# Differential attention heads spread among the latent ones, tail steps placed behind the maxima, first queries loaded by GpSimd

## The chip, the cores and the metric

The kernel runs on one core of one Trainium2 chip. A core has TensorE (PE, matrix multiplications; PEld is its weight load), VectorE (DVE), ScalarE (ACT), GpSimd (POOL) and SyncE (SP, which here issues most of the DMAs). They run side by side and wait for each other through semaphores. The metric is the device time of one execution in microseconds (us), median of three.

## The reference, cut to what matters

One transformer block in f32 on 1024 tokens of width 1024: a modulated RMS norm, one joint input projection, attention by 8 latent heads (MLA, query and key width 96, value width 64) and 4 differential heads (each two softmaxes over width 64, value width 128), an output projection, and then a top-4-of-32 expert layer. The differential head is what matters here:

```python
sc = jnp.einsum('bhcqd,bhckd->bhcqk', qb, k).astype(jnp.float32) * scale
sc = jnp.where(_chunk_causal_mask(blk, s), sc, -jnp.inf)
p = jax.nn.softmax(sc, axis=-1)
w = (p[:, :, 0] - lam * p[:, :, 1]).astype(v.dtype)
return jnp.einsum('bhqk,bhkd->bhqd', w, v)
```

Its result is normalised per head (`o_diff = rms_norm(o_diff, g_subln, ...)`) before the output projection. A query tile of 128 rows, tile t, reads the keys of blocks 0 to t (128 keys each), with a mask in the last one. After attention each tile goes through `x + gt1 * mix`, a second RMS norm and the router, whose choice of four experts per token decides where the expert layer finds its rows.

## The kernel before, in words

The kernel has three stages: a projection stage (a loop over the eight tiles that leaves keys and values in SBUF and writes the queries of each tile to DRAM scratch, `q_scr` and `dq_scr`), the attention stage, and the expert stage. Projection is one `nc.Block()` of the program, attention and experts are the next one; all engines meet between the two. Only the attention stage and its edges are touched.

**Super-blocks.** The query tiles are taken in five super-blocks, `SUPERS = ((3,), (4, 2), (5, 1), (6, 0), (7,))`. In a pair such as (4, 2) the two tiles share each instruction group, so that every super-block but the first has eight key blocks per head (5 + 3), and the first has four.

**Units and items.** A unit is one head (0 to 7 latent, `HM` = 8 to 11 differential) in one super-block, 12 a super-block. A latent unit has one item (a set of scores), a differential unit two. Up to two items are in PSUM (`scores_of(n, ...)`: item n uses half n % 2 of four banks). `UNITS` sets the order of the units.

**Steps.** `attention_plan()` writes out one list of steps, and TensorE, ScalarE, VectorE and GpSimd each walk it in order, each doing its own part of a step:
- `S`: scores of an item on TensorE (L1150 latent, L1163 a differential pair at once), then a mask memset and the maximum on VectorE (L1506, L1508), then the exponential on ScalarE (L1382). A differential pair waits until all exponentials before it are through, as it takes both halves of the score banks.
- `W`: VectorE sums the two exponentials of a differential head, e1 + f * e2 (L1517 to L1523, the sum itself L1520).
- `T`: TensorE turns (transposes) the exponentials or the sum into PSUM banks 4 and 5, four key blocks a group (L1176). VectorE evacuates bank 4 (L1538), ScalarE bank 5 (L1394). A group waits until the bank's last group is evacuated (`group_bank`).
- `PV`: TensorE multiplies the turned weights by v into bank 6 (L1188 latent, L1191 differential), VectorE scales and stores the result (L1547).

The **tail** of a tile (all that follows its attention) is spread among the units of the next super-block: `sq` (squares of the differential heads' results, L1554 and L1555 on VectorE, with a power of -1/2 on GpSimd), `headnorm` (L1560), `oT` (turn of the result through banks 4 and 5, L1128), `mix0` and `mix1` (output projection by halves into bank 7, L1214; VectorE adds the residual, L1586, and for `mix1` waits for ScalarE's square of the row, L1412), `norm` (L1592), `xT` (turn again, L1128), `router` (L1226; top 4 on VectorE, L1595 to L1603), `rank` (L1236) and `slots` (L1622 to L1629; GpSimd then scatters the table's entries, L1049). Bank 7 has one user at a time (`misc`). The tables `alone`, `first`, `second`, `early` and `heads` say at which unit of the next super-block each tail step stands.

**The gate.** `gate(0)` and `gate(1)` make the row of output gates by all partitions (ones times a diagonal, L1231). VectorE builds the diagonal in eight steps (L1607) when it comes to `gate(0)`. After the evacuation of `gate(1)` GpSimd multiplies `wout` by it, eight operations of 128 x 1024 (L1039), which must be done before the first `mix0`.

**Order around the stage's start.** SP is the last to leave the projection block: it waits until the scratch of tile 7 is stored. In the next block it loads the queries of the first super-block (L966, L967), then `wout`, `wr`, `br` and the first rows of x. TensorE's first scores wait for the queries (`s_q`). GpSimd's last work in the projection block is a square root by tile.

## Time and profile before

| | us |
|---|---|
| median of three runs | 2512.83 (2512.7 to 2515.2) |
| profiled execution | 2514.09 |
| its span, first to last instruction | 2512.3 |
| TensorE busy | 2355.2 |
| VectorE busy | 921.3 |
| ScalarE busy | 479.5 |
| GpSimd busy | 242.5 |
| granted TensorE clock, mean | 0.971 |

The projection stage ends at 392, attention and its last tail run to about 917, the expert stage fills the rest. The busy time of an engine is what its instructions cover; register, branch, semaphore and DMA-issuing instructions do not count. The granted clock is 1.00 at 2.4 GHz and 0.50 at 1.2 GHz; a stretch's figure is the mean. In a timeline each row is an instruction or a run of like ones: start, length, engine, line of the kernel, operation, and in brackets how long the engine had been idle before it and who released it.

### The profile page before, as it was taken

To read this page: it belongs to the slowest core of one execution; us is meant where nothing else is said; L and a number is where in the kernel's file an instruction comes from. 1 tells how busy PE (TensorE), PEld (TensorE's weight loads), DVE (VectorE), ACT (ScalarE), POOL (GpSimd) and SP (SyncE) were. 2 spreads that over 40 slices of the span, in tenths; PEclk is the share of its full clock that TensorE was granted. 3 is DMA by queue.
4 is the path that set the end of the run, shared out by engine and by line. 5 is a ranking of instruction groups with operands and counts; after the bars stand their busy time and mean duration, and the time that the engine had idled before them with its cause. 6 is when DMAs were issued, how large, how long until landed. Compare 5 with 4: busy or idle time off the path is not lost.

```text
span 2512.3 us, 32543 instructions
## 1 busy us (share of the span) xinstructions
PE 2355.2 (94%) x12232; PEld 1702.0 (68%) x12232; DVE 921.3 (37%) x2479; ACT 479.5 (19%) x1218; POOL 242.5 (10%) x276
## 2 busy tenths in 40 slices
PE   6999996889899869999999999999999999999993
PEld 3555553565665559999999999999954444444441
DVE  4555554674765432222222222222222222222222
ACT  1121212343333111111111111111111111111112
POOL 0000001110110110000100101111010101000001
PEclk9999998899999979999999999999999999999997
DMA  9222224010110078667777788788899999999984
GB/s 363 82 79 74 73 79 136 1 47 35 38 62 26 18 260 297 238 234 245 256 258 255 257 269 280 267 280 289 294 335 355 356 350 362 353 354 352 357 302 150
DMA packets 276419, 547.52 MB, mean 218 GB/s; under 512 B 11518, under 2 KB 45908, under 8 KB 274364
## 3 DMA queue, kind: packets, MB, share of 16 engines
q1 hardware_dynamic: 261888, 507.48, 56.9%
q0 software_dynamic: 13104, 37.64, 6.3%
q8 instruction: 89, 1.46, 0.2%
q10 hardware_dynamic: 1292, 0.57, 0.1%
q14 instruction: 46, 0.38, 0.0%
HBM read 506.48 MB, written 39.17 MB: 217 GB/s over the span
## 4 chain that ended last, share of the span: by engine, by line
PE 62%; DMA 1%; issue 0%; POOL 0%; DVE 0%; SPq 0%; POOLq 0%; DVEq 0%
PE scores L1280 23%; PE scores L1321 16%; PE bank L1298 11%; PE bank L1341 8%; PE scores L1253 2%; PE bank L1264 1%; PE bank L1312 1%; DMA arena<-in_g_final_dram 0%; DMA x_acc<-arena 0%; POOL arena L1112 0%; DVE arena L1742 0%; DMA arena<-x_hat,arena 0%; SPq L1024 0%; POOLq L849 0%; DVEq L948 0%
## 5 line engine op out<-in xcount | busy, mean ns | idle before, releaser
L1280 PE MATMUL scores<-arena 128*128 128x136 f32 (+10 forms) x4352 | 573.9, 293 | 0.0
L1280 PEld LDWEIGHTS scores<-arena 128*128 128x128 f32 x4352 | 570.3, 196 | 0.0
L1321 PE MATMUL scores<-arena 128*128 128x512 f32 x960 | 420.5, 592 | 0.0
L1321 PEld LDWEIGHTS scores<-arena 128*128 128x128 f32 x960 | 179.2, 189 | 215.8 <-issue 215.8
L1298 PE MATMUL bank<-arena 128*128 128x136 f32 (+10 forms) x2176 | 291.4, 292 | 0.0
L1298 PEld LDWEIGHTS bank<-arena 128*128 128x128 f32 x2176 | 285.1, 189 | 0.0
L1341 PE MATMUL bank<-arena 128*128 128x512 f32 x480 | 213.7, 593 | 0.0
L1707 DVE TENSOR_SCALAR arena<-scores,arena 128x136 f32<-128x136 f32 (+10 forms) x136 | 51.2, 376 | 405.0 <-PE scores L1280 405.0
L497 PE MATMUL scores<-arena 128*128 128x512 f32 (+2 forms) x512 | 185.9, 524 | 3.8 <-ACT arena L564 3.8
L1441 ACT ACTIVATE arena<-arena 128x136 f32<-128x136 f32 (+10 forms) x136 | 45.0, 331 | 583.3 <-DVE arena L1707 583.3
L497 PEld LDWEIGHTS scores<-arena 128*128 128x128 f32 x512 | 97.5, 192 | 86.5 <-issue 57.7
L1341 PEld LDWEIGHTS bank<-arena 128*128 128x128 f32 x480 | 87.7, 190 | 93.5 <-issue 90.2
L1677 DVE TENSOR_TENSOR arena<-scores,arena 128x512 f32<-128x512 f32 x60 | 41.5, 692 | 298.6 <-PE scores L1321 298.6
L1720 DVE TENSOR_SCALAR arena<-bank,arena 128x136 f32<-128x136 f32 (+10 forms) x136 | 59.3, 436 | 248.7 <-PE bank L1298 248.7
L1382 ACT ACTIVATE arena<-scores,arena 128x512 f32<-128x512 f32 (+7 forms) x128 | 93.9, 737 | 227.9 <-DVE arena L1508 227.6
L1069 POOL DMA_INDIRECT x_acc<-arena x49 | 76.9, 1569 | 570.3 <-issue 471.9
L1062 POOL DMA_INDIRECT arena<-x_hat,arena x50 | 48.6, 972 | 847.5 <-PE scores L1253 831.4
L1424 ACT ACTIVATE arena<-scores,arena 128x128 f32<-128x128 f32 (+11 forms) x264 | 101.6, 470 | 122.4 <-PE scores L1253 122.4
L1214 PE MATMUL bank<-arena 128*128 128x512 f32 x256 | 119.1, 617 | 4.2 <-DVE arena L1586 2.4
L1456 ACT ACTIVATE arena<-arena 128x256 f32<-128x256 f32 x60 | 25.0, 417 | 499.3 <-DVE arena L1679 499.3
L1508 DVE TENSOR_REDUCE arena<-scores 128x1 f32<-128x512 f32 (+7 forms) x128 | 97.0, 758 | 4.4
L1214 PEld LDWEIGHTS bank<-arena 128*128 128x128 f32 x256 | 48.6, 196 | 62.3 <-issue 55.0
(264 smaller groups left out, 2193.5 us busy)
## 6 DMA issues: line engine op xcount, KB each, us to landing
arena<-in_w_gate_up_dram SPq DMA_DIRECT2D x128, 2048.0 KB, 9.0
arena<-in_w_down_dram SPq DMA_DIRECT2D x64, 2048.0 KB, 9.0
arena<-in_w_ada_dram SPq DMA_DIRECT2D x33, 512.0 KB, 3.8
arena<-in_b_gate_up_dram SPq DMA_DIRECT2D x15, 1024.0 KB, 9.8
arena<-in_x_dram SPq DMA_DIRECT2D x17, 512.0 KB, 3.8
arena<-in_w_ada_dram SPq DMA_DIRECT2D x4, 2048.0 KB, 18.6
arena<-in_b_down_dram SPq DMA_DIRECT2D x15, 512.0 KB, 12.5
arena<-in_w_in_dram SPq DMA_DIRECT2D x3, 2048.0 KB, 21.6
```

Source lines behind the costliest of these rows:

```text
L497: m = pe.matmul(bank[b][:, 0:n], hT[:, k, :], win[:, k, lo:lo + n], start=(k == 0), stop=(k == KD - 1))
L1069: pool.indirect_dma_start(x_acc, bass.IndirectOffsetOnAxis(ap=idx[0:rows_, at_, b, 0:1], axis=0), y[0:rows_, b, :], None, compute_op=ALU.a ...
L1214: m = pe.matmul(b[:, :], oT[:, k, :], wout[:, k, h * 512:(h + 1) * 512], start=(k == chunks[0]), stop=(k == chunks[-1]))
L1280: m = pe.matmul(bank[j % 4][:, half * 256:half * 256 + n], w_slot[j // JP][:, k, lo:lo + 255:2], xT[:, k, 0:n], start=(k == 0), stop=(k == ...
L1298: m = pe.matmul(bank[4 + m_ % 2][:, 0:n], w_slot[NJ + m_ // MP][:, k, lo:lo + P], actT[:, k, 0:n], start=(k == 0), stop=(k == KD - 1))
L1321: m = pe.matmul(bank[q][:, :], xT[:, k, 0:P], w_slot[q][:, k, :], start=(k == 0), stop=(k == KD - 1))
L1341: m = pe.matmul(bank[4 + q][:, :], actT[:, k, 0:P], w_slot[NJ + q][:, k, :], start=(k == 0), stop=(k == KD - 1))
L1382: m = act.activation(exps_of(n, b0 * P, (b0 + kb) * P), scores_of(n, b0 * P, (b0 + kb) * P), ACT.Exp, bias=nmax[:, c_:c_ + 1], scale=1.0, ...
L1424: m = act.activation(xT[:, k, 0:n], bank[g][:, kk * CAP:kk * CAP + n], ACT.Identity, bias=sh2[:, k:k + 1], scale=a2[:, k:k + 1])
L1508: m = v.tensor_reduce(nmax[:, c_:c_ + 1], scores_of(n, b0 * P, hi), AX_X, ALU.max, negate=True)
L1707: v.tensor_scalar(gate_t[:, 0:n], b[:, 0:n], bc[:, 0, j:j + 1], LIMIT, ALU.add, ALU.min).then_inc(s_gate, 1)
L1720: v.tensor_scalar(yT[:, m_, 0:n], bank[4 + m_ % 2][:, 0:n], bc[:, 2, m_:m_ + 1], gt2[:, m_:m_ + 1], ALU.add, ALU.mult).then_inc(s_yev, 1)
```

## The change

1. The order of the units. Before, one latent head followed each differential one, and the last four latent heads came in a row; now two latent heads follow each differential one. The fifth super-block keeps the old order.
2. In front of a differential head's turn stands the `PV` of the unit before it, which stood behind the turn ("sum in front of turn": the sum has that product as cover).
3. `sq` and `headnorm` of a tile move to the end of its super-block and into the first units of the next (`late`), except in the last; `oT` of a tile that is alone moves one unit back.
4. ScalarE and VectorE walk `vector_plan(steps)`: a tail step is held back until the next `T`, `PV` or turning step, so behind the maxima (and exponentials) of the scores that come next. A second step of bank 7 lets the held ones go first. TensorE and GpSimd keep the list itself.
5. The eight diagonal steps of the gate stand ahead of the first maxima.
6. The queries of the first super-block are loaded by GpSimd at the end of the projection block, into the same place, once the last up-projections are through (they read the weights that lie there) and tile 3 is stored. They have a semaphore of their own, `s_qf`.

To make 6 possible the names of the attention stage's tiles are carved before the projection block instead of behind it, at the same addresses; the whole block of code moves in the text of the diff, unchanged but for GpSimd's lines, and is left out below. An unused semaphore goes.

```diff
-UNITS = (HM, 0, HM + 1, 1, HM + 2, 2, HM + 3, 3, 4, 5, 6, 7)
+SPREAD = (HM, 0, 1, HM + 1, 2, 3, HM + 2, 4, 5, HM + 3, 6, 7)
+LAST = (HM, 0, HM + 1, 1, HM + 2, 2, HM + 3, 3, 4, 5, 6, 7)
+def units_of(s):
+
+    return LAST if s == NS - 1 else SPREAD
...
-    alone = ((1, "oT"), (3, "mix0"), (4, "mix1"), (6, "norm"), (7, "xT"), (8, "router"), (9, "rank"), (11, "slots"))
+    alone = ((2, "oT"), (3, "mix0"), (4, "mix1"), (6, "norm"), (7, "xT"), (8, "router"), (9, "rank"), (11, "slots"))
...
-    heads = ((8, "sq", 0), (9, "headnorm", 0), (9, "sq", 1), (10, "headnorm", 1))
+    heads = ((8, "sq", 0), (9, "headnorm", 0))
+    late = ((11, 0, "sq", 0), (0, 1, "headnorm", 0), (1, 1, "sq", 1), (2, 1, "headnorm", 1))
...
+        if n and u >= HM:
+            put("PV", *units[n - 1])
         put("T", s, u)
-        if n:
+        if n and u < HM:
             put("PV", *units[n - 1])
...
-        for when, kind, part in heads:
-            if when == at and part < len(SUPERS[s]):
-                put(kind, ORDER.index(SUPERS[s][part]), 0)
+        if s == NS - 1:
+            for when, kind, part in heads:
+                if when == at:
+                    put(kind, ORDER.index(SUPERS[s][part]), 0)
+        for when, back, kind, part in late:
+            if when == at and s >= back and s - back < NS - 1 and part < len(SUPERS[s - back]):
+                put(kind, ORDER.index(SUPERS[s - back][part]), 0)
...
+TAILS = ("gate", *MIXES, "norm", "router", "rank", "slots", "sq", "headnorm")
+BANKED = ("gate", *MIXES, "router", "rank")
+
+def vector_plan(steps):
+
+    plan, held = [], []
+    for step in steps:
+        if step[0] in TAILS:
+            if step[0] in BANKED and any(kind in BANKED for kind, *_ in held):
+                plan += held
+                held = []
+            held.append(step)
+            continue
+        if step[0] in ("T", "PV", *TURNS):
+            plan += held
+            held = []
+        plan.append(step)
+    return plan + held
...
+                pool.wait_ge(ev["up1"], now(NT - 1))
+                pool.wait_ge(ev["uq1"], now(NT - 1))
+                pool.wait_ge(ev["stored"], now(SUPERS[0][0]))
+                for part, t, _, _ in parts_of(0):
+                    pool.dma_start(qTb[0:QK, part].rearrange("p h n -> p (h n)"), q_scr[t, 0:QK]).then_inc(s_qf, 16)
+                    pool.dma_start(dqTb[:, part].rearrange("p h n -> p (h n)"), dq_scr[t]).then_inc(s_qf, 16)
...
-                        if n % 16 == 0:
+                        if n == 0:
+                            pe.wait_ge(s_qf, 32 * len(SUPERS[0]))
+                        elif n % 16 == 0:
                             pe.wait_ge(s_q[i % 2], queries(i))
...
-                for kind, i, u, g0 in steps:
+                for kind, i, u, g0 in vector_plan(steps):
...
+                for k in range(KD):
+                    v.tensor_scalar(o_sb[:, 1, 0, k * P:(k + 1) * P], ident, mods[:, 16 + k:17 + k], None, ALU.mult).then_inc(s_gt1, 1)
```

On TensorE a round of the middle super-blocks now reads, for the second differential head of the third one: scores of head 9 (a pair), turn of 1, product of 0, [mix], scores of 2 and 3, product of 1, turn of 9, [mix], turn of 2, product of 9, scores of head 10. Before it read: scores of 9, turn of 0, product of 8, scores of 1, turn of 9, product of 0, scores of 10, with the tail steps among them. On VectorE the order of the first round of that super-block is now: maxima of head 8, evacuation of the turn of 7, W of 8, maxima of 0 and 1, `sq` and `slots` of tiles of the super-block before and the one before that, product of 7 stored, evacuation of the turn of 8, `headnorm`, evacuation of the turn of 0.

## Rows read from the trace of the kernel before

**Rows 1.** Page, part 1: engine, busy us (share of the span), instructions.
```profile
PE 2355.2 (94%) x12232; PEld 1702.0 (68%) x12232; DVE 921.3 (37%) x2479; ACT 479.5 (19%) x1218; POOL 242.5 (10%) x276
```

**Rows 2.** Windows, one per super-block: engine busy us (instructions), granted clock, DMA share, GB/s.
```profile
402.26:455.47 53.21, 38.10 (x161) 23.37 (x161) 34.61 (x84) 14.88 (x37) 19.98 (x9) 0.78 0.35 115
455.47:539.86 84.39, 77.92 (x432) 54.12 (x431) 54.04 (x146) 33.28 (x88) 2.52 (x3) 0.92 0.11 35
539.86:645.54 105.68, 95.13 (x521) 66.65 (x520) 64.24 (x179) 37.34 (x100) 11.31 (x13) 0.97 0.14 43
645.54:747.87 102.33, 91.98 (x522) 64.30 (x521) 64.53 (x183) 37.35 (x100) 11.02 (x12) 1.00 0.11 38
747.87:881.49 133.62, 117.17 (x570) 73.73 (x569) 66.91 (x170) 36.48 (x75) 14.35 (x16) 0.96 0.07 24
```

**Rows 3.** Timeline around the attention start: start us, us, engine, operation, [idle before].
```profile
384.62 4.12 PE L536 MATMUL bank<-arena 128*128 128x384 f32 x12
...
390.97 1.08 PE L557 MATMUL scores<-arena 128*96 128x128 f32 x8 [0.48 <-DVE arena L654]
...
396.69 0.35 SPq L966 DMA_DIRECT2D arena<-q_scr  x1
...
396.70 0.24 POOL L1034 IOTA arena<- 128x128 f32 x1 [24.77 <-POOLq L373]
...
402.27 2.08 PE L1163 MATMUL scores<-arena 64*128 64x512 f32 x4 [10.21 <-DMA arena<-dq_scr]
```

**Rows 4.** Source line of GpSimd's table loads: issue ns min/median/max; landing us.
```profile
L1058 POOL DMA_DIRECT2D arena<-table x5: 743/792/1359, 904.0 to 996.0; - x5
DMA to landing us min/median/max: 2.2/4.0/7.5
```

**Rows 5.** Timeline, first super-block, four key blocks.
```profile
404.58 0.69 DVE L1508 TENSOR_REDUCE arena<-scores 128x1 f32<-128x512 f32 x1
...
405.31 0.69 ACT L1382 ACTIVATE arena<-scores,arena 128x512 f32<-128x512 f32 x1 [12.58 <-DVE arena L1508]
...
407.42 0.75 DVE L1520 SCALAR_TENSOR_TENSOR arena<-arena 128x512 f32<-128x512 f32 x1
...
445.95 1.02 PE L1150 MATMUL scores<-arena 96*128 96x512 f32 x2
```

**Rows 6.** Timeline, first super-block: gate and GpSimd's products.
```profile
425.05 2.01 PE L1231 MATMUL bank<-arena 128*128 128x512 f32 x2 [4.15 <-DVE arena L1607]
...
431.80 18.96 POOL L1039 TENSOR_TENSOR arena<-arena 128x1024 f32<-128x1024 f32 x8 [34.76 <-DVE arena L1610]
...
434.79 1.69 DVE L1518 SCALAR_TENSOR_TENSOR arena<-arena 128x1 f32<-128x1 f32 x1
...
439.36 1.12 PE L1176 MATMUL bank<-arena 128*128 128x128 f32 x4 [3.60 <-DVE arena L1520]
```

**Rows 7.** Timeline, third super-block, eight key blocks.
```profile
542.09 0.96 DVE L1508 TENSOR_REDUCE arena<-scores 128x1 f32<-128x768 f32 x1
...
545.16 1.99 PE L1150 MATMUL scores<-arena 96*128 96x512 f32 x6 [0.55 <-ACT arena L1382]
...
547.28 1.42 DVE L1520 SCALAR_TENSOR_TENSOR arena<-arena 128x768 f32<-128x768 f32 x2
...
548.75 1.09 PE L1176 MATMUL bank<-arena 128*128 128x128 f32 x8 [1.60 <-DVE arena L1520]
...
549.68 1.90 PE L1188 MATMUL bank<-arena 128*128 128x64 f32 x16
...
553.29 2.00 PE L1163 MATMUL scores<-arena 64*128 64x512 f32 x12 [1.72 <-ACT arena L1382]
...
559.68 0.63 PE L1128 MATMUL bank<-arena 128*128 128x128 f32 x4 [1.58 <-DVE arena L1538]
```

**Rows 8.** Timeline: a tail pass on VectorE; scores under a lower granted clock.
```profile
836.66 0.69 DVE L1555 TENSOR_REDUCE arena<-arena 128x4 f32<-128x512 f32 x1
...
561.26 3.20 PE L1150 MATMUL scores<-arena 96*128 96x512 f32 x6
```

More of the change, by code:

```diff
@@ L357, in hybrid_block @@
         junk = carve(arena, dqk_at, QR)[0]
+        at = work
+        wout, at = carve(arena, at, KD, D)
+        pbuf, at = carve(arena, at, 4, D)
+        pT, at = carve(arena, at, 2, KD, P)
+        qTb, at = carve(arena, at, 4, HM, P)
+        dqTb, at = carve(arena, at, 4, HD, P)
+        oT, at = carve(arena, at, KD, P)
+        xb, at = carve(arena, at, 2, D)
+        xh, at = carve(arena, at, D)
+        h2T, at = carve(arena, at, KD, P)
+        wr, at = carve(arena, at, KD, NE)
+        br, at = carve(arena, at, NE)
+        nmax, at = carve(arena, at, 16)
+        sums, at = carve(arena, at, 16)
+        inv, at = carve(arena, at, 8)
+        fac, at = carve(arena, at, 8)
+        st2, at = carve(arena, at, 16)
+        lg, at = carve(arena, at, NE)
+        v8, at = carve(arena, at, 8)
+        i8, at = carve(arena, at, 8)
+        i8f, at = carve(arena, at, TOPK)
+        hot, at = carve(arena, at, TOPK, NE)
+        chosen, at = carve(arena, at, NE)
+        earlier, at = carve(arena, at, NE)
+        slot_f, at = carve(arena, at, NE)
+        w4, at = carve(arena, at, 8)
+        s4f, at = carve(arena, at, TOPK)
+        slots, at = carve(arena, at, 2, TOPK)
+        entry, at = carve(arena, at, 2, TOPK, 2)
+        sq, at = carve(arena, at, HD, P)
+        assert at <= route_at, (at, route_at)
+        o_sb, at = carve(arena, ARENA - 4 * D, 2, 2, D)
+        assert 4 * D <= (NW - in_kv) * SLOT
+        i8 = i8.bitcast(U32)
+        slots = slots.bitcast(I32)
+        entry_i, entry_f = entry.bitcast(I32), entry
+        s_q = [sem("s_q0"), sem("s_q1")]
+        s_qf = sem("s_qf")
         names = ("pKV pQ pDQ pDK pDV tKV tQ up0 up1 uq0 uq1 tDQ tDK tK0 tK1 tN0 tN1 "
@@ L867, in queries @@
         def queries(s):
-            return sum(32 * len(SUPERS[q]) for q in range(s % 2, s + 1, 2))
+            return sum(32 * len(SUPERS[q]) for q in range(s % 2, s + 1, 2) if q)
         def o_of(j):
@@ L964, in _ @@
                         sp.wait_ge(s_scores, 16 * (s - 1))
[L965 to L967 removed]
+                    if s:
+                        for part, t, _, _ in parts_of(s):
+                            sp.dma_start(qTb[0:QK, s % 2 * 2 + part].rearrange("p h n -> p (h n)"), q_scr[t, 0:QK]).then_inc(s_q[s % 2], 16)
+                            sp.dma_start(dqTb[:, s % 2 * 2 + part].rearrange("p h n -> p (h n)"), dq_scr[t]).then_inc(s_q[s % 2], 16)
                     if s == 0:
@@ L1496, in inverse @@
                     return inv[:, U % 4 * 2:U % 4 * 2 + np_]
-                for kind, i, u, g0 in steps:
+                for kind, i, u, g0 in vector_plan(steps):
                     if kind == "S":
@@ L1604, in _ @@
                     elif kind == "gate":
-                        if i == 0:
-                            for k in range(KD):
-                                v.tensor_scalar(o_sb[:, 1, 0, k * P:(k + 1) * P], ident, mods[:, 16 + k:17 + k], None,
-                                                ALU.mult).then_inc(s_gt1, 1)
                         v.wait_ge(s_m7, misc_of[kind, i] + 1)
```

65 lines of the change are left out of this document (14 added, 51 removed).

## The prediction, made before the changed kernel was run

> **What bounds the kernel now.** I read the page first: TensorE is busy 94% of the span and heads the chain of waits [rows 1], so only its waits and its slow stretches can be won. Next came the windows, one for each of the five super-blocks of the attention stage, which is the only stage the change touches [rows 2]. First column less second is TensorE's waiting: 15.1, 6.5, 10.6, 10.4 and 16.5 us, 59 in all. The granted clock is the second loss: it is 1.2 or 2.4 GHz, so a mean of 0.78 over 53.2 us is 23.4 us at the lower one. The same six score multiplications took 3.20 us at the lower clock [rows 8] and 1.99 at the higher [rows 7]. Third came the timeline of single waits. Three places stand out.
>
> At the stage's start TensorE ends the projections at 392.05 and begins the first scores at 402.27, after 10.21 us for the query load that SP issued at 396.69 [rows 3]. In the first super-block it waits 4.15 us for VectorE's eight gate products and 3.60 us for a weighted sum (W) that ran beside GpSimd's 18.96 us of products [rows 6]. From the third on it waits 1.60 for W, 1.72 for an exponential and 1.58 for an evacuation, small waits that recur [rows 7].
>
> **Start: queries by GpSimd.** Its three waits are over when the last q up-projection ends, 384.62 + 4.12 = 388.74 [rows 3]; tile 3 was stored long before. GpSimd is idle then (24.77 us of idle end at 396.70). Two issues at 0.74 to 1.36 and a landing 2.2 to 7.5 us after the issue, 4.0 in the middle [rows 4], give 391 to 399, with 395 taken; these rows are of 2 KB loads, the new ones are 384 and 256 KB. The next block of the program opens at 396.7 for other reasons (SP waits for tile 7's store), so scores start at 396.85 instead of 402.27: -5.4 us. The late end, 399, leaves -3.2; if the loads were served only after the block opened, nothing is gained. No queue suffers: SP loses two issues in front of w_out, GpSimd has nothing behind them.
>
> **Gate products moved to the front.** Eight VectorE steps of 128 columns, together at most the 4.15 us wait and by their width about 0.25 each, so some 2 us, now run from 396.9 on while TensorE makes the first pair of scores (2.08 us, [rows 3]). That covers them; uncovered they would cost 2. The 4.15 us wait [rows 6] goes.
>
> **First super-block, walked step by step.** Durations for four blocks [rows 5]: maximum 0.69 and 0.14 for its memset, exponential 0.69 and about 0.1, W 0.75 and 0.4 around it, a latent score 1.02; by the widths I take turn 0.6, product with v 1.0, pair 1.1. New order of a round: pair, turn, product, two latent scores, product, turn of the mixed head. Without GpSimd the round is nearly full: VectorE has W ready 3.8 us after the pair, TensorE is there after 0.6 + 1.0 + 2.0 + 1.0 = 4.6 plus short waits. GpSimd's products now start at about 421.5 and last to 440.5; the W of heads 10 and 11 fall in, each lengthened by the 3.5 us seen before (4.57 from 434.79 to the turn at 439.36, [rows 6], where 0.3 and the 0.75 of rows 5 would do). Waits by the walk: 1.8 for the first exponential, 0.8 for the first evacuation, 2.8 + 1.5 behind the first long W, 2.2 + 2.2 behind the second: 11.4 against 15.1. Lower clock: 23.4 us before, of which TensorE was busy some 13, so a cost of 6.5. Its first part followed the 10.21 us of idle, which is halved, and the dips behind the long W stay two; I take 19 us and a cost of 5.6. Sum: -3.7 - 0.9 = -4.6 us, bounds -8 (no dips) and 0 (every gap comes back).
>
> That 1-column step took 1.69 us while a product ran beside it [rows 6]. The Trainium skill (SBUF — State Buffer, SBUF: two separate sides) says that VectorE, with two operands in SBUF, and GpSimd lock a pair of ports against each other for a whole instruction. By it each of W's two such steps can lose one product, 18.96 / 8 = 2.37 us, so 4.7 a W instead of 3.5, and this part would be -2.2 instead of -4.6. By that rule, the trace agrees: only such steps are long there.
>
> **Super-blocks 2 to 4.** The new round for eight blocks, counted from the end of a pair at 539.86 + 2.00 = 541.86 [rows 7]: an exponential is through 3.3 us later (the latent scores start at 545.16) and W 6.9 later (548.75). Before, the mixed head's turn had only turn, product and one latent score in front of it and waited 1.60. Now TensorE does turn and product to 2.9, waits 0.4, two scores to 7.1, product to 9.0, and the turn without a wait. So the four W waits go, as intended.
>
> What comes late next is the turn of the latent head right behind it. Both go through the same two PSUM banks, and no product stands between them now. VectorE evacuates the first only after W (6.9), two maxima (about 1.65 each: 0.96 for the first six of eight blocks), and whatever tail steps are held behind the maxima. So 10.2 without a tail, then 0.3 for the product's output and 0.7 for the copy: 11.2, and ScalarE's half 12.3, against TensorE at 10.1: 1.2 to 2.2 us of wait. At the seam of each super-block "sq" is held there: two passes of 0.69 [rows 8] and 0.2, and in the third and fourth one slots or rank step of about 1.2 besides. That makes 3.7 in the second and 4.0 in each of the others. Where a mix (7 us on TensorE) or xT lies between the turns, they cost nothing.
>
> Second super-block, one tile's tail: first round 1.7 (the four-block turn covers less) + 3.7; second round 2.0, oT waiting for evacuations behind both maxima, as the 1.58 of rows 7; third 4.2, because mix1 is held behind the maxima and makes VectorE wait for ScalarE's square before it can evacuate; fourth 1.7 behind the router. Together 13.3 against 6.5: +6.8. Its lower clock (13.5 us before) should be shorter, 9 us, as there the first super-block's gaps had caused it: -2. Net +5, bounds -3 and +9.
>
> Third and fourth: seam 4.4 each, 0.5 at mix1, 2.0 to 2.3 at the first xT, 2.5 at the second xT: 9.7 + 9.7 against 21.0: -1.6. The clock was down 6.3 us in the third and not at all in the fourth. A seam of 4 us should bring one dip in each, and I take one more in each behind a short wait, as at 561 [rows 8]: about 13 us down against 6.3, +3.4. Net +2, bounds -8 (half the waits, no dips) and +7.
>
> **Fifth super-block.** Units keep their order; the product goes in front of the mixed turn, which hides a W wait of 1.2, and "sq" held behind the maximum gives as much back. The 3 to 4 us waits near its end and the closing tail are unchanged. +0.5, bounds -3 and +3.
>
> **Sum.** -5.4 - 4.6 + 5 + 2 + 0.5 = -2.5 us. The profiled execution took 2514.09 us (span 2512.3), so 2511.6 by it. The median of the runs shown is 2512.83, 1.3 lower, and I forecast from that: 2510.4 us. The expert stage behind only shifts.
>
> **The rivals.**
> *A, the waits really go (faster).* VectorE's maxima ahead of its tail steps let the exponentials run on, and the back-to-back turns fall mostly under tail work. For it: VectorE is busy only 34.6 to 66.9 us of each super-block [rows 2], so it is order and not load that makes TensorE wait. Against it: the strict order on VectorE at the seams. Price: the sums for super-blocks 2 to 4 become -3 instead of +7: 2510.4 - 10 = 2500; half of it, 2505.
> *B, the two turns back to back decide (slower).* Place: mixed turn and next latent turn of every round without a mix between them, seven in super-blocks 2 to 4. It decides once VectorE's work behind W (maxima, held tail, output) outlasts TensorE's two scores and product by more than the 1.60 that W cost. If each seam also pulls the clock down for 7 us and the first super-block gives only half of its 4.6, super-blocks 2 to 4 cost +14 instead of +7: 2510.4 + 7 + 2.3 = 2519.7. The clock did fall at 561 behind waits of no more than 1.72 us [rows 7, 8]. The Trainium skill (TensorE: Matmul & The Clock Gate, A second HAM failure mode: psum-queue depth-cycling) says that frequent short idles between groups, as they cycle through PSUM banks, bring the lower clock too. By that rule the dips would come at more places than the seams, and B is the case to expect.
> *C, the queries are not there earlier.* GpSimd's transfers are served late, or its pending loads hold up the end of the block. The start stays at 10.2: 2510.4 + 5.4 = 2515.8. For it: all rows of its queue are small; against it: 8 us between 388.7 and 396.7.
>
> **How the numbers follow.** Forecast 0.42, with 2507 to 2514 as its own range; A 0.32, B 0.18, C 0.08. The range for 8 in 10 takes in A's middle and B: 2500 to 2520. A difference of 0.2%, 5 us, is what can be told from no change: faster means below 2507.8, slower above 2517.9. A lies there nearly whole, with a little of the forecast: 0.36 faster. B and a part of C: 0.21 slower. The rest, 0.43, is within.
>
> **What would show it.** First scores at about 396.9 instead of 402.3 confirm the start; at 399 or more, C. The second super-block's first pair (455.47 before) at about 445.5. No wait for the gate products; two long W beside GpSimd are still there. In super-blocks 2 to 4 no wait of a mixed turn for W, but one of a latent turn for VectorE's evacuation, near 4 us at each seam; the second super-block 89 us long instead of 84.4, the third and fourth 104 to 105 instead of 105.7 and 102.3. Wrong it would be if the seams show 1 us or less, or if the clock stays up throughout (A), or is down for more than 30 us behind 446 (B).

## The result: slower, and where the time went

Over nine runs each the changed kernel took 2523.34 us in the median (2519.7 to 2529.32), the kernel before 2515.16 (2512.7 to 2516.19). The ratio is 1.0035, with a 95% interval of 1.0024 to 1.0046. So the change costs 8 us; forecast was 2510.4, and 2523.34 lies outside the range of 2500 to 2520. Of the 12.9 us between forecast and result 2.3 are the kernel before itself, whose median was 2512.83 in the three runs shown and 2515.16 in nine. The profiled execution is the longest of the nine, 2529.32 us with a span of 2527.3, against the 2514.09 of the profile before. The table below therefore has to account for 15 us and not for 8: 6 us of the changed kernel's figures are this execution's own, and probably most of them belong to the column of busy time, as its granted clock over the span was 0.963 where that of the run at the median was 0.967.

The windows of the changed kernel, one for each super-block, answer to [rows 2]. Columns: TensorE's window, its length, then the busy time of TensorE, its weight loads, VectorE, ScalarE and GpSimd, the granted clock, DMA share and GB/s.

```profile
398.23:446.95 48.72, 36.68 (x160) 22.78 (x160) 34.68 (x82) 14.99 (x37) 19.27 (x10) 0.78 0.41 138
446.95:536.65 89.70, 77.60 (x431) 55.64 (x430) 52.90 (x143) 33.38 (x88) 1.58 (x2) 0.92 0.11 33
536.65:644.15 107.50, 96.50 (x522) 69.54 (x521) 63.67 (x179) 37.45 (x100) 11.11 (x12) 0.94 0.14 43
644.15:754.97 110.82, 99.18 (x521) 69.89 (x520) 64.15 (x183) 37.45 (x100) 11.75 (x12) 0.91 0.10 35
754.97:896.61 141.64, 122.20 (x569) 76.48 (x569) 69.20 (x176) 36.31 (x75) 17.30 (x18) 0.92 0.06 23
```

Length less TensorE's busy time is its waiting. The busy time of an unchanged set of instructions grows only with the clock, so the two columns split each difference:

| part | before | after | difference | of it waiting | of it busy (clock) | forecast |
|---|---|---|---|---|---|---|
| projections end later | 392.05 | 393.13 | +1.1 | | | 0 |
| gap to the first scores | 10.21 | 5.10 | -5.1 | -5.1 | | -5.4 |
| super-block 1 | 53.21 | 48.72 | -4.5 | -3.1 | -1.4 | -4.6 |
| super-block 2 | 84.39 | 89.70 | +5.3 | +5.6 | -0.3 | +5 |
| super-blocks 3 and 4 | 208.01 | 218.32 | +10.3 | +1.7 | +8.6 | +2 |
| super-block 5 | 133.62 | 141.64 | +8.0 | +3.0 | +5.0 | +0.5 |

The closing tail (35.5 and 35.3) and the expert stage (1595.3 and 1595.4) did not change. The end of the projections varies from one execution to another (391.07 in the profile of the start alone, which has the same edit there), so its +1.1 is not put down to the change. The start, the first and the second super-block came out near the forecast, the second by two errors that cancel. The third to fifth lost 18.3 us where 2.5 were expected, 13.6 of it in busy time.

The start, in the timeline of the changed kernel (start us, us, engine, line, operation, [idle before <- releaser]), against [rows 3]:

```profile
390.50 0.72 POOL L534 DMA_DIRECT2D arena<-q_scr  x1 [17.04 <-PE bank L623]
...
391.20 0.60 POOL L535 DMA_DIRECT2D arena<-dq_scr  x1
...
393.97 0.36 SPq L488 DMA_DIRECT2D q_scr<-arena  x1
...
398.23 1.22 PE L1216 MATMUL scores<-arena 64*128 64x512 f32 x2 [5.10 <-PEq L454]
```

The queries are asked for 7 us before the block opens and TensorE now waits for the block itself (PEq); the last work ahead of it is the store that SP issued at 393.97.

One seam, the third super-block's, as the prediction walked it:

```profile
547.25 1.04 PE L1229 MATMUL bank<-arena 128*128 128x128 f32 x8
...
548.93 0.68 DVE L1609 TENSOR_TENSOR arena<-arena 128x512 f32<-128x512 f32 x1
...
551.53 0.17 DVE L1680 CAST arena<-arena 128x4 int32<-128x4 f32 x1
...
551.81 0.68 DVE L1593 COPY arena<-bank 128x512 f32<-128x512 f32 x1
...
552.64 1.62 PE L1229 MATMUL bank<-arena 128*128 128x128 f32 x8 [4.35 <-DVE arena L1593]
```

From 548.93 to 551.6 VectorE does the squares and the slots that were held behind the maxima; only then comes the evacuation (L1593) for which the second of two turns has waited since 548.29. The forecast was 4.4, the row says 4.35, and 4.61 in the fourth super-block. So these two seams were sized rightly; the second super-block's, forecast at 3.7, took 2.44. The kernel below with only the slack steps held keeps these waits and is 17 us faster, so they are not what the 18 us are about.

The kind of place that was not priced is this one, in the fifth super-block, whose order of heads is the old one:

```profile
802.76 0.11 DVE L1561 MEMSET scores<- 64x64 f32 x1 [6.34 <-issue]
802.91 1.22 DVE L1563 TENSOR_REDUCE arena<-scores 128x1 f32<-128x1024 f32 x1
804.05 0.68 DVE L1641 TENSOR_TENSOR arena<-bank,arena 128x512 f32<-128x512 f32 x1
804.17 1.12 ACT L1435 ACTIVATE arena<-scores,arena 128x1024 f32<-128x1024 f32 x1 [9.93 <-DVE arena L1563]
804.20 1.04 PE L1229 MATMUL bank<-arena 128*128 128x128 f32 x8
...
805.27 1.04 ACT L1465 ACTIVATE arena<-arena 128x1024 f32<-128x1024 f32 x1
...
806.44 0.15 DVE L1543 TENSOR_SCALAR arena<-arena 128x1 f32<-128x1 f32 x1 [1.71 <-ACT arena L1465]
...
806.64 0.68 DVE L1593 COPY arena<-bank 128x512 f32<-128x512 f32 x1
...
807.47 1.06 PE L1179 MATMUL bank<-arena 128*128 128x128 f32 x8 [2.23 <-DVE arena L1593]
```

VectorE is idle for 6.34 us, does the maximum, then the mix addition (L1641) held behind it, and then sits another 1.71 us on the mean of squares, because ScalarE's square (L1465) follows the addition and an exponential. The evacuation is behind all that, and TensorE waits 2.23 us for it. The kernel before, at the same place:

```profile
789.85 0.69 DVE L1586 TENSOR_TENSOR arena<-bank,arena 128x512 f32<-128x512 f32 x1 [3.87 <-PE bank L1214]
791.75 0.15 DVE L1488 TENSOR_SCALAR arena<-arena 128x1 f32<-128x1 f32 x1 [1.22 <-ACT arena L1412]
...
792.06 1.22 DVE L1508 TENSOR_REDUCE arena<-scores 128x1 f32<-128x1024 f32 x1
793.20 0.68 DVE L1538 COPY arena<-bank 128x512 f32<-128x512 f32 x1
...
794.03 0.63 PE L1128 MATMUL bank<-arena 128*128 128x128 f32 x4
```

There addition, square and mean run while TensorE makes the next scores (1.89 us from 789.58), the maximum starts just after these are there, and the next turn (794.03) waits for nothing.

### The profile page after: what moved, and what is told of

The parts are those of the page before. It is cut to its first block, busy times and chain, and to the rows that moved or that the text cites. A ratio compares the mean times of both kernels' runs of the same rounds, so it can differ in the third digit from the quotient of the medians.

```text
span 2527.3 us, 32538 instructions
## 1 busy us (share of the span) xinstructions
PE 2369.3 (94%) x12232; PEld 1714.9 (68%) x12232; DVE 921.4 (36%) x2479; ACT 479.8 (19%) x1218; POOL 244.4 (10%) x278
## 4 chain that ended last, share of the span: by engine, by line
PE 62%; DMA 1%; issue 0%; POOL 0%; DVE 0%; SPq 0%; POOLq 0%; DVEq 0%
PE scores L1333 22%; PE scores L1374 16%; PE bank L1351 11%; PE bank L1394 8%; PE scores L1306 2%; PE bank L1317 1%; PE bank L1365 1%; DMA arena<-in_g_final_dram 0%; DMA x_acc<-arena 0%; POOL arena L1163 0%; DVE arena L1793 0%; DMA arena<-x_hat,arena 0%; SPq L1075 0%; POOLq L899 0%; DVEq L998 0%
```

## The experiments

Theories. O: the new order of TensorE's units, with turns behind each other, loses the time (rival B of the prediction). H: holding tail steps behind the maxima loses it. C and K: what part the clock plays. Later two more: F, holding costs because the held steps stand straight in front of an evacuation; L, it costs because the tail's own chain (mix, norm, turn, router) runs late. Every kernel was timed in five rounds beside the kernel before; times are medians, ratios are to the kernel before with their 95% interval. There were four sets of kernels, and the kernel before, timed in each, took 2515.75, 2515.24, 2518.07 and 2515.86 us. A difference between the medians of two kernels of different sets is therefore uncertain by up to 3 us beyond their own spread; where this matters, the difference by the ratios stands beside it.

### Which part of the change

**The start alone**: the kernel before with GpSimd's query loads and the gate's diagonals first.

> The start alone: the kernel before with GpSimd's early load of the first queries and the gate's diagonals first, everything else in the old order. The new order has cost what the start gave and more: the changed kernel stands 8.2 us behind the kernel before, although its gap at attention's opening is 5.1 us shorter and its first super-block 4.5 us. Theory O (the new order of TensorE's units loses the time) and theory H (the tail steps held behind the maxima lose it) both expect this kernel 5 to 8 us faster than before (2507 to 2510), with the gap at 5.1 us, the later super-blocks as before. Theory C (the clock alone: any shift of the start brings other seconds at the lower clock) expects no gain that can be measured, 2513 to 2518, the 5.1 us lost again at a lower granted clock in the super-blocks.

Measured: 2508.29 us, 0.9969 (0.9956 to 0.9982). The start's gain is kept to the end. Both O and H expected this (2507 to 2510) and stand; C, which expected 2513 or more, falls. This kernel is the base of those below that have the old order.

**Start and holding**, TensorE's order old:

```diff
-                for kind, i, u, g0 in steps:
+                for kind, i, u, g0 in vector_plan(steps):   # ScalarE and VectorE
```

> The kernel with the start alone, and VectorE and ScalarE walking their own plan (tail steps held behind the maxima); TensorE's order is the old one. Theory O: as fast as the start alone, within 3 us (2507 to 2512). Theory H: 8 us or more slower than the start alone, 2516 or later, with the waits of TensorE for the turns' evacuation (DVE L1593) back in the later super-blocks.

Measured: 2541.94 us, 1.0102 (1.0085 to 1.0119). Holding alone costs 33.6 us on the old order. Third and fourth super-block, with the start alone and then with holding:

```profile
529.61:635.22 105.61, 94.98 (x521) 66.84 (x520) 64.80 (x183) 37.39 (x100) 11.91 (x13) 0.97 0.14 43
635.22:740.24 105.02, 96.56 (x522) 67.22 (x521) 64.48 (x183) 37.40 (x100) 11.02 (x12) 0.95 0.11 37
```

```profile
535.49:650.78 115.29, 102.46 (x521) 70.35 (x520) 63.20 (x179) 37.17 (x100) 11.13 (x12) 0.91 0.13 40
650.78:765.76 114.98, 99.11 (x520) 69.29 (x520) 63.42 (x181) 37.17 (x100) 11.79 (x12) 0.93 0.10 34
```

Of the 19.6 us, 9.6 are waiting and 10.0 busy time.

**The changed kernel without holding**: the reverse edit of the last, in the changed kernel.

> The changed kernel with VectorE and ScalarE walking TensorE's order again (no tail step held behind the maxima). Theory O: the two turns behind each other stay, so does their wait of 4.3 to 4.6 us at a seam; within 3 us of the changed kernel (2520 to 2526), or slower. Theory H: 8 us or more faster than the changed kernel, 2515 or less.

Measured: 2513.8 us, 0.9989 (0.9978 to 0.9999), so 9.5 us faster than the changed kernel, as H expected (2515 or less) and O did not. O keeps a smaller part: this kernel is 5.5 us slower than the start alone, with the new order of units and tail steps as the only difference. Its interval overlaps that of the start alone a little, but the same comparison with the slack steps held, further down, comes to 3.9 us the same way. So the 8.2 us against the kernel before are some 7.5 gained by the start, 5.5 lost by the new order and 9.5 lost by holding. The second to fifth super-block:

```profile
442.29:536.53 94.24, 80.81 (x431) 58.28 (x430) 53.19 (x143) 33.61 (x88) 1.59 (x2) 0.88 0.10 31
536.53:641.47 104.94, 95.32 (x522) 68.25 (x521) 64.33 (x179) 37.45 (x100) 11.47 (x12) 0.95 0.14 44
641.47:748.63 107.16, 98.32 (x521) 68.73 (x520) 64.99 (x183) 37.44 (x100) 10.91 (x12) 0.92 0.11 36
748.63:882.85 134.22, 116.96 (x569) 73.51 (x568) 70.34 (x176) 36.55 (x75) 16.33 (x18) 0.96 0.07 24
```

The fifth loses 7.4 us of its excess, the fourth 3.7, the third 2.6; the second is 4.5 longer.

**A differential head's turn in front of the sum again**, as before:

```diff
-        if n and u >= HM:
-            put("PV", *units[n - 1])
         put("T", s, u)
-        if n and u < HM:
+        if n:
             put("PV", *units[n - 1])
```

> The changed kernel with a differential head's turn in front of the sum of the head before it, as before. Theory O in my walk: the mixed turn then comes before the product of the latent head ahead of it, and the product stands between the mixed turn and the next latent turn, so the seam waits of 4.35 and 4.61 us for DVE L1593 shrink by the product's 2 us each; but the mixed turn itself comes sooner behind W and behind the last latent turn, and waits for these instead (3 to 6 us for a long W). If turns behind each other are what costs, 3 to 8 us faster than the changed kernel (2515 to 2520); if the wait only changes its name, within 2 us of it (2521 to 2525).

Measured: 2531.89 us, 1.0062 (1.0048 to 1.0076), 8.5 us slower than the changed kernel. A miss in both directions I had named: with all tail steps held, the product in front of the turn is a part of the change that pays. In this kernel TensorE waits for W again in the second to fifth super-block, three times and 6.1 us together, where the changed kernel does not wait for it at all.

**The old order of heads**, all else as changed:

```diff
-    return LAST if s == NS - 1 else SPREAD
+    return LAST
```

> The changed kernel with only the order of heads put back in all super-blocks (differential and latent heads by turns, no two turns of latent heads in a row); the sum in front of the turn, the later tail steps and the holding stay. The old order with holding took 2541.9 and the changed kernel 2523.3 to 2525. If the new order of heads is what makes holding bearable (two latent heads give VectorE a turn between the long W steps), this is 8 us or more slower than the changed kernel (2532 or later); if the sum in front of the turn did it (undoing that cost 8.5 us), it is within 4 us of it (2520 to 2528).

Measured: 2528.82 us, 1.0049 (1.0031 to 1.0066). Expected was 2532 or later, or 2520 to 2528. With its runs spread from 2517.6 to 2535.8 and its interval over that of the changed kernel (1.0024 to 1.0046) it settles only this: while everything is held, putting the old order of heads back gains nothing.

### Why holding costs

**Held steps let go behind the evacuation instead of in front of it**, on the start alone and on the changed kernel:

```diff
-        if step[0] in ("T", "PV", *TURNS):
+        if step[0] in TURNS:
             plan += held
             held = []
         plan.append(step)
+        if step[0] == "T":
+            plan += held
+            held = []
```

> Old order of TensorE with the new start, VectorE and ScalarE still holding tail steps behind the maxima, but letting them go behind the next turn's evacuation and no longer ahead of it. Theory F (what costs in holding is the place: tail steps of up to 2.7 us straight in front of the evacuation that TensorE's next turn waits for): near the start alone, 2506 to 2516, against 2541.9 with the tails in front of the evacuation. Theory L (what costs is that the tail's own chain, mix to norm to turn to router, runs late, and its steps on TensorE wait): 2530 or later, as holding is now longer still.

> The changed kernel with the same edit: held tail steps are let go behind the next turn's evacuation. Its two seams (4.35 and 4.61 us for DVE L1593) have 2.7 us of held steps in front of the evacuation, the two waits for the tail's turns (3.17 and 3.18) have 1.65. Theory F: these go, and the whole is 8 to 15 us faster than the changed kernel, 2508 to 2515. Theory L: no faster than 2520.

Measured: 2548.03 us, 1.0136 (1.0118 to 1.0154), and 2525.0, 1.0051 (1.0034 to 1.0068). F falls in this form: moving all held steps behind the evacuation gains nothing, and 6.1 us are lost on the old order. The evacuations come sooner, but the waits go on to other steps. On the start alone with this edit TensorE waits 8.5 us in the second to fifth super-block for evacuations of turns (10.4 with the start alone), but 9.8 for W (3.0), 8.5 for a mix addition before the next mix (2.3) and 4.9 for the norm (none).

**Only the slack steps held** (squares, head norm, slots) or **only the chain held** (gate, mix, norm, router, rank), both on the start alone:

```diff
+HELD = ("sq", "headnorm", "slots")     # or ("gate", *MIXES, "norm", "router", "rank")
...
+        if step[0] in TAILS and step[0] not in HELD:
+            plan += held
+            held = []
+            plan.append(step)
+            continue
```

> The start alone with only those tail steps held behind the maxima whose result TensorE does not need soon (the heads' squares and norm, the slots); those of the chain mix, norm, router, rank run where TensorE's order puts them. Theory L (holding costs by the chain's delay): within 3 us of the start alone, 2505 to 2512. Theory F' (any held step in front of an evacuation costs its length and the clock behind it): 5 us or more slower, 2513 or later.

> The start alone with only the chain's steps held (gate, mix, norm, router, rank), squares, head norm and slots where TensorE's order puts them. Holding all of them cost 33.6 us. Theory L: most of it is here, 20 us or more behind the start alone, 2528 or later. If the rest of the steps carried it: under 2520.

Measured: slack 2501.95 us, 0.9943 (0.993 to 0.9956); chain 2533.86, 1.0063 (1.0051 to 1.0075). The slack kernel is faster than either theory expected (2505 to 2512, or 2513 and later). Holding is harmless, even good, for steps whose operands are there; for the chain it costs 25.6 us by the medians, 23.7 by the ratios. The slack steps stand in front of the same evacuations, so standing there is not enough to cost time.

**The chain split**: only the mix additions, or only norm, router and rank (the same edit with these lists).

> The start alone with only the mix additions held (0.69 us each). In the start alone VectorE idles 75 us over 16 additions until TensorE's product is there, and the addition then runs beside TensorE's next scores; held, it runs behind the maxima, in front of the evacuation, and the norm behind it is late. If this is what costs 25.5 us: 2525 or later. If it is the longer steps (norm 0.75, rank and router 2 us): under 2515.

> The start alone with norm, router and rank held and the mix where it was. The counterpart: under 2515 if the mix additions carry the loss, 2520 or later if norm, router and rank do; 2516 to 2520 if they share it.

Measured: mix 2532.72 us, 1.0054 (1.0041 to 1.0067); the rest 2511.93, 0.9986 (0.9974 to 0.9997). The additions, 0.69 us each, carry 24.4 of the 25.6 (by the ratios 21.4 of 23.7); the rest cost 3.6, within overlapping intervals. Waits of VectorE over the second to fifth super-block (releaser: total, times, longest), with the start alone and then with the mix held:

```profile
DVE arena L1634 <- PE bank L1260: 84.6, 19, 7.2
...
DVE scores L1554 <- PE scores L1209: 25.8, 12, 4.4
DVE scores L1554 <- PE scores L1196: 13.9, 14, 3.0
DVE arena L1536 <- ACT arena L1458: 9.7, 8, 1.2
```

```profile
DVE scores L1561 <- PE scores L1216: 61.9, 15, 8.7
DVE scores L1561 <- PE scores L1203: 61.0, 16, 9.2
DVE scores L1561 <- issue: 23.1, 4, 6.3
...
DVE arena L1543 <- ACT arena L1465: 14.4, 8, 1.9
```

In the first VectorE idles 84.6 us for the mix products and has the addition done when the scores come. In the second it idles 146.0 us where it was 124.3, but now for the scores; when they come it has maximum and addition to do, and it idles again for the square, 14.4 us instead of 9.7, with an evacuation behind it. TensorE's waits over the same stretches show where it is paid: the evacuations of turns come later, 19.4 us instead of 10.4. W comes later too (second row of each), but nearly as much with only the slack held (5.7), where nothing is lost. First with the start alone, then with the mix held:

```profile
PE bank L1172 <- DVE arena L1586: 10.4, 9, 1.6
PE bank L1222 <- DVE arena L1568: 3.0, 3, 1.6
```

```profile
PE bank L1179 <- DVE arena L1593: 19.4, 12, 2.7
PE bank L1229 <- DVE arena L1575: 6.7, 5, 2.1
```

Third and fourth super-block with the mix held:

```profile
533.78:649.63 115.85, 101.18 (x522) 71.83 (x521) 64.69 (x182) 37.12 (x100) 11.42 (x13) 0.92 0.12 39
649.63:768.27 118.64, 105.65 (x521) 72.32 (x520) 63.62 (x183) 37.12 (x100) 11.02 (x12) 0.88 0.10 33
```

They are 23.9 us longer than with the start alone: 8.6 of waiting and 15.3 of busy time. The profiled execution is again the longest of its kernel (2538.5 us, 32.5 more than the profile of the start alone, where the medians are 24.4 apart), so a part of the busy time is this execution's own. The busy time goes with the clock, whose lower level held for 47.0 us here and 16.8 there; whether waits bring it down is tested below.

**The changed kernel with only the slack held** (the same edit in it):

> The changed kernel with only squares, head norm and slots held; mix, norm, router and rank run on VectorE and ScalarE where TensorE's order puts them. If the new order of heads were sound and only the chain's holding hurt, this comes to the start alone or below, 2508 or less. If the new order costs by itself (without holding it stood 5.5 us behind the start alone, most of it in the second super-block), 2510 to 2516.

Measured: 2505.85 us, 0.9959 (0.9946 to 0.9973). That is 17.5 us less than the changed kernel and 3.9 more than the old order with the slack held. The waits of a turn behind a turn are all still there (L1600 is its evacuation, L1236 its turn). First its row, then that of the changed kernel:

```profile
PE bank L1236 <- DVE arena L1600: 14.4, 5, 4.4
```

```profile
PE bank L1229 <- DVE arena L1593: 15.1, 5, 4.6
```

**Holding in the first two super-blocks only**, in the changed kernel:

```diff
-        if step[0] in TAILS:
+        if step[0] in TAILS and at < two:   # two: the first score of the third super-block
```

> The changed kernel holding tail steps in the first two super-blocks only. Without holding the whole was 9.5 us faster than the changed kernel, but the second super-block 4.5 us longer (94.2 against 89.7), where only tile 3's tail runs. If the two effects add by stage, this gives both: the second near 89.7, third to fifth near 105, 107 and 134 as without holding, the whole 2508 to 2511. If the second super-block's difference was the clock's chance, it stays at 2512 to 2516.

Measured: 2516.88 us, 1.0004 (0.9991 to 1.0017), above both expected ranges. Inconclusive. Its second super-block took 91.24 us and its fourth 113.83 with the clock at 0.87, where the kernel without holding, whose order is the same from the third on, had 107.16 at 0.92. Its runs went from 2513 to 2528. Whether holding helps the second super-block stays open; with only the slack held it took 89.64, so nothing there asks for the chain to be held.

### The clock

**Waits filled, nothing else moved**: the changed kernel repeats transposes it has just done (same source, same bank) in four places ahead of its longest waits.

```diff
+AGAIN = {(2, HM): 4, (3, HM): 4, (2, 5): 3, (3, 5): 3}
...
-                            for k in range(g, g + 4):
+                            for k in AGAIN.get((i, u), 1) * tuple(range(g, g + 4)):
```

> The changed kernel, where TensorE repeats transposes it has just done (the same source to the same bank) in four places in front of its longest waits of the third and fourth super-block: the mixed turn at the two seams four times instead of once (3.1 of 4.35 and 4.61 us filled), the turn ahead of the two waits for the tail's turns three times (2.1 of 3.17 filled). No step that anybody waits for comes later by this. Theory K (the idle stretches bring the lower clock, 32.8 us of it in these two super-blocks against 6.3 before): these two super-blocks lose half of it or more and are 6 to 12 us shorter together; the whole near 2515. If the clock follows the mean load and not these gaps: unchanged within 2 us, 2522 to 2526, and the lower clock in these two blocks still 25 us or more.

Measured: 2519.27 us, 1.0015 (1.0003 to 1.0027), 4.1 less than the changed kernel and between the two expectations (near 2515; 2522 to 2526). The two super-blocks, in a profile of 2516.17 us:

```profile
536.91:639.86 102.95, 95.50 (x562) 69.69 (x561) 63.48 (x179) 37.67 (x100) 11.56 (x12) 1.00 0.14 44
639.86:744.91 105.05, 97.32 (x561) 69.35 (x561) 63.96 (x183) 37.57 (x100) 11.76 (x12) 0.98 0.11 37
```

Twice (1 - clock) times length is the time at the lower clock: 32.8 us in the changed kernel, 4.2 here. They are 10.3 us shorter together, with 80 transposes more (40 in each, by the counts 562 and 561 against 522 and 521). The 10.3 compare the slowest execution of the changed kernel with one of the faster ones of this; for the whole the medians give 4.1 us, and the two intervals overlap a little. Around the seam, the changed kernel and then this one:

```profile
553.00:554.00 1.00, 1.00 (x7) 1.00 (x6) 0.66 (x3) 0.00 (x0) 0.70 (x2) 0.50 0.03 1
```

```profile
547.50 3.66 PE L1230 MATMUL bank<-arena 128*128 128x128 f32 x32
552.90 1.06 PE L1230 MATMUL bank<-arena 128*128 128x128 f32 x8 [1.74 <-DVE arena L1594]
...
553.00:554.00 1.00, 1.00 (x10) 1.00 (x11) 0.81 (x3) 0.00 (x0) 0.69 (x2) 1.00 0.01 0
```

The turn begins at nearly the same moment, and the clock behind it is 2.4 instead of 1.2 GHz. The 32 transposes took 3.66 us where 8 took 1.04, so 2.6 of the 4.35 us were filled (3.1 had been estimated). So here a wait cost itself and the slow work behind it.

**The start alone with waits filled**, by the same means in six places (identity turned into a free bank where nothing can be repeated):

```diff
+                pe.wait_ge(ev["qup0"], now(NT - 1))      # behind the projections
+                for _ in range(32):
+                    pe.transpose(bank[4][:, 0:P], ident, ident)
...
+AGAIN = {("S", 12): 4, ("T", 0, 6): 5, ("xT", 6): 5}
...
+                    elif kind == "norm" and i == NT - 1:
+                        for _ in range(22):
+                            pe.transpose(bank[4][:, 0:P], ident, ident)
...
+                for _ in range(30):                      # ahead of the first gathered rows
+                    pe.transpose(bank[4][:, 0:P], ident, ident)
```

> The start alone, and TensorE repeats transposes or matmuls it has just done, with the same result, or turns the identity into a free bank, in front of its long waits: behind the projection (32 turns, 4.4 of 5.1 us), three of the first super-block's last scores (3.49 us wait for W), four of its turn of head 6 (3.86), four of the turn of x ahead of the last tile's first turn (3.09), 22 turns behind the last mix (3.0 of 3.59) and 30 turns ahead of the expert stage (4.2 of 7.65). By theory K (the idle stretch brings the lower clock for the work behind it; filling four such waits took 28.6 us of lower clock out of two super-blocks and 10.3 us off them) the first super-block's 21 us and the first half of the second's 17 us at the lower clock shrink by half, the whole is 6 to 14 us faster than the start alone, 2494 to 2502. If only the places of the changed kernel were like that: 2505 to 2509.

Measured: 2502.41 us, 0.9931 (0.9912 to 0.9951), 5.9 less than the start alone by the medians, 9.6 by the ratios, and just past the edge of what was expected (2494 to 2502). Its profiled first super-block took 46.77 us at a clock of 0.85 instead of 48.15 at 0.78, and the fifth 130.3 instead of 133.0, but unfilled kernels reach that too: the changed kernel with the slack held had 45.47 at 0.84 and 130.4. What repeats is the closing tail: 35.2 us with the start alone and 36.2 with the slack held became 32.8 and, in the next kernel, 33.6. The first turns of the expert stage's rows, behind the 30 repeated ones, took 1.97 us in both filled kernels, 3.28 and 3.65 in the two unfilled.

**Both gains together**, slack held and waits filled:

> The start alone, with squares, head norm and slots held (worth 6.3 us by itself) and the repeated turns of the fill (worth 5.9 us by itself). The first acts in the second to fourth super-block, the fill in the first, the fifth and the closing tail, so they should add: 2494 to 2499, against 2515 to 2518 before. If both live from the same clock: 2499 to 2502.

Measured: 2495.85 us, 0.9914 (0.9897 to 0.993). They add, as the first expectation said (2494 to 2499), and this kernel beats the one before by 20 us and the changed one by 27.

## Why the prediction was wrong, step by step

- *Start, -5.4*: the gap fell by 5.1, and the start alone is worth 7.5 us in the medians. The sign given for it, first scores at 396.9, did not come: they start at 398.23, as the projections ended 1.1 us later in this profile. C falls all the same, as they wait for the block and not for the queries.
- *Gate products and W*: right, no wait for the gate products is left, nor one for W in super-blocks 2 to 4.
- *First super-block, -4.6*: -4.5, with two long W as said; behind each, TensorE waited 3.16 and 3.29 us. One of them has steps of 2.21 and 2.80 us where 0.22 and 0.75 would do, so it was lengthened by 4.0, where 3.5 was taken from [rows 6]. By the port lock of the Trainium skill (SBUF — State Buffer, SBUF: two separate sides) it was 4.7 at most, one GpSimd product (18.95 / 8 = 2.37) for each step. The measured 4.0 lies inside that bound and nearer to my 3.5, and the -2.2 worked out by the rule for the whole part did not come. The part's terms were -3.1 of waits and -1.4 of busy time, forecast -3.7 and -0.9.
- *Second super-block, +5*: +5.3, but this is in part luck. The waits grew by 5.6 where 6.8 were forecast, and the lower clock gave back 0.3 instead of 2.
- *Third and fourth, waits -1.6, clock +3.4*: the seams right at 4.35 and 4.61, but both terms failed. The waits came to +1.7, 3.3 us more than forecast: 11.0 and 11.6 us where 9.7 each were worked out, with 3.17 and 3.18 at the second xT instead of 2.5, and two mix additions held in each block at no price. For the clock I allowed one dip for a seam and one for a short wait, 13 us at the lower clock. It was 32.8, and busy time rose by 8.6. Filling four waits took it down to 4.2, so dips do belong to these waits. How much of the excess over 3.4 is the change's cannot be told from one profile: the fourth super-block's busy time differs by 6.4 us (98.3 and 104.7) between two kernels with the same order there.
- *Fifth, +0.5*: the step that failed most clearly. I priced what is held there as "sq" alone. Also held are four mix additions and what hangs on them, the square and the mean, as at 804.05. It cost +8.0, 3.0 of waits and 5.0 of busy time; without holding the stage fell back to 134.2, and with only the slack held to 130.4. Over the whole kernel, holding the chain on top of the slack costs 17.5 us (2523.34 against 2505.85), where the prediction had 0.5 at mix1 in the third and fourth, a part of the second's 4.2, and nothing in the fifth.
- *Rival B* came nearest in time, and its sign, over 30 us at the lower clock behind 446, was passed in the third and fourth super-block alone (32.8). The sign does not set B apart, though: by [rows 2] the kernel before has 30.5 us at the lower clock in its second to fifth super-block. Nor does B's mechanism decide. The turns behind each other wait as long in the 2505.85 us kernel, and the new order as a whole costs 4 to 5.5 us. The Trainium skill's rule on short idles between groups of multiplications (TensorE: Matmul & The Clock Gate, A second HAM failure mode: psum-queue depth-cycling), which I had put beside B, agrees with this trace in that the clock fell behind waits of 1.6 to 4.6 us.
- *Rival A* had a sound core: steps whose operands are ready do belong behind the maxima (6.3 us on the start alone, 8.0 in the changed order).
- *The common root*, as far as the runs show it (that the mix additions carry the loss is measured on the old order only, the reason is read from the waits): I walked the held steps only where two turns meet. Holding was worked out as a matter of what stands in front of an evacuation, while it counts as well what the engine would have done in its idle time before. VectorE was idle for the product ([rows 2] has it busy only 64 of 106 us), and that idle time was the addition's cover. I named the cover of each step that was moved forward, and of none that was moved back.

What stays open: how much of the excess busy time the change causes, the reason why the new order by itself costs 4 to 5.5 us, the second super-block's share (holding seemed to save 4.5 us there, and the run meant to show it did not), and how much of the slack steps' 6.3 us is fewer waits and how much clock. In its profile the third and fourth super-block waited as long as with the start alone (19.5 and 19.1 us) and were 6.1 us shorter in busy time.

## What to carry to other kernels

Ahead of an in-order engine's urgent step, put what waits for a product that is under way, and behind it what has its operands; a held step gives up the idle time in front of it and is paid where somebody waits. A wait of TensorE costs more than its length, so price the slow work behind it too: in the profiles here about as much again or more. Where a wait can't be removed, repeated multiplications inside it cost nothing and can keep the clock up: here 80 transposes, some 8.7 us of them (2.62 twice and 1.75 twice), stood in two super-blocks that were 10.3 us shorter in the profile; the whole kernel gained 4.1 us in the median.

## What was not expected of the hardware

- The lower clock can be kept away by useless work. Behind the 4.35 us wait the granted clock was 0.50 from 553 to 554; with 2.6 us of it filled by repeated transposes it was 1.00.
- An execution's clock varies by itself. The kernel with norm, router and rank held ran mostly near 2511, but its profiled execution took 2523.33 and had its fourth super-block at 0.83, with 8.9 us of waiting, no more than the others. A difference of under 10 us in busy time between two single profiles says little; only the medians over several executions decide.
- The dips follow short waits too, but not each one: behind the 1.64 us wait that ends at 593.83 in the changed kernel the clock was down until 597, behind one of 1.59 at 693.69 in the start alone it stayed up.
